# A four-layer hybrid decoder trunk: order and form of the first norm, start of the input loads, and the rank of the next task's norm

## The edit

The first task's norm and the final norms no longer take the path with VectorE's adds: every square goes to TensorE by itself. The scheduler is told about twice the bytes for the first third's loads, so that it takes them to land later. The loads of the second third wait for block 0 of GB, those of the last third for the first convolution output (Y 6, block 0), both in the first task. CW is loaded ahead of all else. The next task's norm gets a larger handicap for its squares and adds (14 for 8), its root (14 for 0) and its scalings (9 for 1).

```diff
--- before.py
+++ after.py
@@ -26,7 +26,8 @@
 MSW = 8 * 384
 PIECES = ((0, 8), (8, 8), (16, 6))
 POOLS = {"ps": 8, "tmp": 13, "rf": 2, "rm": 2, "f": 4, "m": 2}
-CLS_IN = 8.0
+CLS_IN = 14.0
+CLS_NRM = 9.0
 CLS_EV = -3.0
 MIX_TILES = 186
 FFN_TILES = 610
@@ -461,9 +462,9 @@
             return (lambda: bank(out_v, n), [(lambda kc=kc: wv()[:, kc, col:col + w], lambda kc=kc: nrm(buf, kc, b, n),
                                               [sk, ("N", buf, kc, b)]) for kc in range(ks)], [out_v])
 
-        def sums(chunks, n, src, keys, after=(), copy=False, cls=0.0):
-
-            if len(chunks) == 8 and T2:
+        def sums(chunks, n, src, keys, after=(), copy=False, cls=0.0, paired=True):
+
+            if len(chunks) == 8 and paired:
                 bk, sqs = Val("ps"), []
                 acc = [Val("tmp"), Val("tmp")]
                 for c0 in range(0, 8, 2):
@@ -501,12 +502,12 @@
                 cur[0].w += w * n * COL
             return bk
 
-        def rstd(bk, n, inv_n, kind):
+        def rstd(bk, n, inv_n, kind, cls=0.0):
             rb = Val(kind)
             P.add("act", [(lambda e: e.activation(rbt(rb, n), bank(bk, n), AF.Ln, bias=EPSC[:, 0:1], scale=inv_n),
                            [("EPSC",)], [bk, rb], [], None, 1),
                           (lambda e: e.activation(rbt(rb, n), rbt(rb, n), AF.Exp, scale=-0.5), [], [rb], [], None, 1)],
-                  0.55 + 0.0015 * n, pos=cur[0].pos(), tab="lnexp", alloc=[rb])
+                  0.55 + 0.0015 * n, pos=cur[0].pos(), tab="lnexp", alloc=[rb], cls=cls)
             return rb
 
         def scaled(rb, chunks, n, src, keys, gcol, dst, dstkeys, cls):
@@ -525,14 +526,14 @@
 
             def keys(c):
                 return ("H", t, c, b)
-            bk = sums(list(range(8)), n, src, keys, after, cls=cls)
-            rb = rstd(bk, n, 1.0 / D, kind)
+            bk = sums(list(range(8)), n, src, keys, after, cls=cls, paired=task > 0 and not final)
+            rb = rstd(bk, n, 1.0 / D, kind, cls)
             if final:
                 scaled(rb, list(range(8)), n, src, keys, lambda c: VEC[:, DEPTH * NVL + c:DEPTH * NVL + c + 1],
                        lambda c: src(c, 1), keys, 0.0)
             else:
                 scaled(rb, list(range(8)), n, src, keys, lambda c: vcol(l, goff, c),
-                       lambda c: nrm(buf, c, b, n), lambda c: ("N", buf, c, b), 1.0)
+                       lambda c: nrm(buf, c, b, n), lambda c: ("N", buf, c, b), CLS_NRM if cls else 1.0)
 
 
         def mixer(task):
@@ -545,7 +546,8 @@
             for b in range(nb):
                 hnorm(task, b, 0, "rm", after, cls=CLS_IN if task else 0.0)
             if t == 0:
-                dma(CW[:], cw[l], 32000, writes=[("CW",)])
+                if task:
+                    dma(CW[:], cw[l], 32000, writes=[("CW",)])
                 dma(LNB[:], lnb[l], 393000, writes=[("LNB",)])
                 dma(WSA[:], wsA[l], 25000, writes=[("WSA",)])
                 dma(BSP[:], bsP[l], 196000, writes=[("BSP",)])
@@ -951,6 +953,7 @@
                             reads=[("H", t, k0 + k, b) for k in range(4)])
 
 
+        dma(CW[:], cw[0], 32000, writes=[("CW",)])
         dma(VEC[:], vec, 100000, writes=[("VEC",)])
         cur[0] = Stream(-1.0, 1.0, 1.0)
         pool(lambda e: e.memset(ONES[:], 1.0), 128, [], [("ONES",)])
@@ -976,12 +979,12 @@
 
 
         for k in range(NTASK + 1):
-            if k < NT:
-                for b, (g0, n, _) in enumerate(THIRDS[k]):
-                    w = 4 if k else 2
+            for t in ((0,), (1, 2), ())[min(k, 2)]:
+                for b, (g0, n, _) in enumerate(THIRDS[t]):
+                    w = 4 if t else 2
                     for k0 in range(0, 8, w):
-                        dma(H[:, k0:k0 + w, g0:g0 + n], xin[:, k0:k0 + w, g0:g0 + n], 512 * w * n,
-                            writes=[("H", k, k0 + c, b) for c in range(w)], after=[("G", 0, 1)] if k else [])
+                        dma(H[:, k0:k0 + w, g0:g0 + n], xin[:, k0:k0 + w, g0:g0 + n], (512 if t else 1000) * w * n,
+                            writes=[("H", t, k0 + c, b) for c in range(w)], after=(None, [("G", 0, 0)], [("Y", 6, 0)])[t] if t else [])
             if k < NTASK:
                 cur[0] = Stream(k + MSTART, MLEN, MIX_TILES * width(k) * COL)
                 mixer(k)
```

## What the kernel has to compute

```python
a = rmsnorm(h, g_mix); z = a @ w_in          # columns for groups A, B and C
y_a = gate_b * dwconv3(gate_c * xa)
y_b = gelu(u) * (causal(w_s) @ layernorm(gelu(v)) + b_s)      # 128-token chunks
y_c = silu(layernorm(dwconv31(c_in1 * sigmoid(c_in2)) + b))
h += concat(rmsnorm(y_a), rmsnorm(y_b), rmsnorm(y_c)) @ w_out
h += (silu(f @ w_gate) * (f @ w_up)) @ w_down  with f = rmsnorm(h, g_ffn)
h += sigmoid(rmsnorm(h, g_ple) @ w_ple_gate) * (p @ w_ple_proj)
...
y = rmsnorm(h, g_final)                      # after the fourth layer
```

## The kernel as it stood

| what | value |
|---|---|
| measured time, median of 3 (lowest to highest) | 3370.72 us (3369.08 to 3371.53) |
| profiled execution: its own time / span of the core shown | 3370.0 us / 3368.6 us |
| TensorE (PE) busy over the span | 3238.8 us, 96% |
| VectorE (DVE) / ScalarE (ACT) busy | 1922.0 us / 1645.5 us |
| PE busy in 0 to 200 us | 140.66 us |
| PE busy in 3200 to 3368 us | 142.84 us of 168 |
| share of the DMA engines in 60 to 80, 80 to 100, 160 to 200 us | 0.86, 0.23, 1.02 |
| PE waits, 240 to 3330 us: for DMA of Y<-GB, for DVE's TMP (the norm's adds) | 16.8 us, 14.2 us |

### One profiled run, no edit

The page is one execution under the profiler, slowest core; times in us unless marked ns, Lnnn a source line. Parts: engine busy times, 40 slices in busy tenths (PEclk is TensorE's granted clock), DMA queues, the critical chain, the costliest instruction groups (busy, mean ns, idle before and its releaser), DMA issues.

```text
span 3368.6 us, 65137 instructions; the slowest of 8 cores (3354.7 to 3368.6 us)
## 1 busy us (share of the span) xinstructions
PE 3238.8 (96%) x22388; PEld 2026.6 (60%) x22388; DVE 1922.0 (57%) x3789; ACT 1645.5 (49%) x2518; POOL 789.3 (23%) x1172
## 2 busy tenths in 40 slices
PE   5889999999999999999999999999999999999997
PEld 2455556666665555665666565666666566566674
DVE  4824664583583575466466458357447546845835
ACT  5533555355366364355546635536445644553613
POOL 2020232232122123122213213222312311221312
PEclk9999999999999999999999999999999999999998
DMA  6476566766667557667666565765666755676684
GB/s 158 78 144 104 91 121 121 100 117 114 108 108 130 95 90 141 107 103 127 104 117 126 98 101 90 140 110 98 130 110 102 137 91 103 126 138 102 115 145 95
DMA packets 149327, 381.91 MB, mean 113 GB/s; under 512 B 20880, under 2 KB 73232, under 8 KB 149008
## 3 DMA queue, kind: packets, MB, share of 16 engines
q0 software_dynamic: 92864, 330.28, 58.6%
q1 hardware_dynamic: 56144, 47.47, 4.8%
HBM read 673.71 MB, written 12.78 MB: 204 GB/s over the span
## 4 chain that ended last, share of the span: by engine, by line
PE 89%; DMA 4%; DVE 3%; SPq 2%; issue 1%; ACT 1%; POOL 0%; DVEq 0%; ACTq 0%; POOLq 0%
PE PS L413 84%; DMA Y<-GB 2%; PE PS L622 2%; PE PS L497 1%; DVE NRM L514 1%; SPq L609 1%; SPq L401 1%; PE PS L482 1%; DMA MSLOT<-w_mix 1%; DMA FSLOT<-w_ffn 1%; DVE TMP L476 1%; PE PS L764 1%; DMA BSP<-bsP 0%; DVE TMP L936 0%; DMA H<-xin 0%
## 5 line engine op out<-in xcount | busy, mean ns | idle before, releaser
L413 PE MATMUL PS<-NRM,FSLOT 128*128 128x384 bf16 (+1 forms) x9984 | 1633.9, 318 | 10.4 <-DVE TMP L936 4.0
L413 PEld LDWEIGHTS PS<-NRM,FSLOT 128*128 128x128 bf16 x9984 | 975.9, 98 | 580.9 <-issue 32.3
L413 PE MATMUL PS<-NRM,MSLOT 128*128 128x384 bf16 (+1 forms) x4608 | 782.5, 319 | 12.1 <-DVE NRM L514 11.1
L413 PE MATMUL PS<-ACTB,FSLOT 128*128 128x384 bf16 (+1 forms) x4608 | 766.9, 317 | 1.2 <-DMA FSLOT<-w_ffn 0.5
L405 POOL DMA_DIRECT2D FSLOT<-w_ffn x468 | 254.1, 543 | 1590.7 <-PE PS L413 1466.5
L413 PEld LDWEIGHTS PS<-NRM,MSLOT 128*128 128x128 bf16 x4608 | 451.7, 98 | 279.9 <-issue 24.4
L891 DVE TENSOR_TENSOR ACTB<-TMP,PS 128x384 bf16<-128x384 f32 (+1 forms) x528 | 276.8, 530 | 589.3 <-PE PS L413 513.9
L413 PEld LDWEIGHTS PS<-ACTB,FSLOT 128*128 128x128 bf16 x4608 | 446.7, 98 | 262.5 <-issue 8.9
L889 ACT ACTIVATE TMP<-PS 128x384 f32<-128x384 f32 (+1 forms) x528 | 244.5, 472 | 595.7 <-PE PS L413 512.2
L910 DVE TENSOR_TENSOR H<-H,PS 128x384 f32<-128x384 f32 (+1 forms) x576 | 303.1, 530 | 300.8 <-PE PS L413 297.1
L472 ACT ACTIVATE TMP<-H 128x768 bf16<-128x768 f32 (+1 forms) x312 | 245.4, 804 | 229.0 <-DVE H L910 114.3
(11 more groups left out here) (86 smaller groups left out, 1924.7 us busy)
## 6 DMA issues: line engine op xcount, KB each, us to landing
FSLOT<-w_ffn POOLq DMA_DIRECT2D x420, 512.0 KB, 6.5
MSLOT<-w_mix POOLq DMA_DIRECT2D x84, 768.0 KB, 8.5
MSLOT<-w_mix POOLq DMA_DIRECT2D x36, 512.0 KB, 6.0
FSLOT<-w_ffn POOLq DMA_DIRECT2D x48, 384.0 KB, 4.6
Y<-GB SPq DMA_DIRECT2D x128, 103.0 KB, 10.9
y<-H SPq DMA_DIRECT2D x10, 768.0 KB, 10.8
H<-xin SPq DMA_DIRECT2D x6, 768.0 KB, 16.1
Y<-GB SPq DMA_DIRECT2D x32, 144.0 KB, 10.8
```

Of the source, the lines that this page charges most:

```text
L413: ops.append((lambda e, out_f=out_f, l_=l_, r_=r_, i=i, n=len(pairs): e.matmul(out_f(), l_(), r_(), start=(i == 0), stop=(i == n - 1)), li ...
```

## Timing with the edit

The edit saved 0.64% of the run time.

The changed kernel takes 3350.84 us against 3370.72 us before, each the median of five executions; the ratio is 0.9936 (95% interval 0.9919 to 0.9953), so it is faster by 0.6%.

What follows compares the result with a forecast made beforehand. The prediction took TensorE to bound nearly the whole kernel, with only its idle time to win. Terms of -6 -10 -5 +4 +3 made about -14 us, with block 1's part -17: 3354 us, range 3341 to 3367.

Steps and rivals of the forecast that it cites:

- three gains: TensorE idle time to be won: 6 us at the start, 10 us at the last third's loads, 5 us at group norms.
- Start: Kernel start: block 0's root can begin near 16.5 us instead of running at 22.97, 6 us off.
- 3 more for block 1: Kernel start: a little more off for block 1, taking the sum from about -14 to -17 us.
- Loads of the last third in the first task instead of the second: Second task: TensorE waits 12.4 us for a shifted copy; loads begun in the first task take 10 us off.
- crowding charge of 4: First task, 30 to 80 us: three loads crowd weights and shifted copies, engines already 86% busy or more; 4 us added.
- the way to a slower kernel: Early loads block first-task shifted copies as in the second, and later norms stall TensorE: 3382 us; slower 0.05.
- Group norms of the first task: First task: TensorE waits 4.33 and 7.72 us during the next norm; its stepping back saves perhaps 5 us.
- In the later tasks such waits are few: Later tasks: few TensorE waits like the first task's at group norms; no gain counted.
- the handicap was a risk there: Eleven following tasks: later norms may come late enough to stall TensorE 1 to 2 us each.
- More matmuls: Final norms and first task's sum: six more matmuls for each of eight norms, 0.16 us each, about 4 us added.
- the last norm gives back 1: Last norm: returns 1 us of the about 4 us for more matmuls, leaving +3.

## Looking back

### Why the sum came out right, and for which reasons it should not have

The forecast was 3354 us and the measured time is 3350.84 us. That is luck in the main: one of three gains came as forecast, the others did not, and errors in both directions cancelled. In what follows, a stretch is the time from one task's first feed-forward matmul to the next task's, given as the median of the eight cores.

**The main cause.** What makes the changed kernel faster is the larger handicap of the next task's norm, the time that the scheduler adds to an operation's ready time before it takes the lowest, and in it above all the reciprocal root's. Put into the old kernel alone, a root handicap of 8 (equal to that of the squares, instead of 0) gave a ratio of 0.9914 (0.9894 to 0.9934), 3343 to 3346 us. The whole handicap alone gave 3345.55 and 3343.29 us. Each of the other three parts alone gave nothing or a loss: early loads 1.0027 (1.0006 to 1.0048), the first task's norms 1.0007 (0.9995 to 1.0019), the final norms 1.0005 (0.9991 to 1.0018). And with everything but the handicap the kernel took 3361.54 and 3367.17 us, some 15 us more than with it. The root's handicap was not taken out of the changed kernel by itself, and no run parts the squares' handicap of 14 from 8.

**The chain.** A task's norm is made for two blocks of columns. Before, the root of block 0 went ahead of block 1's last three squares on ScalarE, with a table load of 1.28 us each way, block 1's last adds on VectorE stood behind block 0's eight scalings, and the two roots ran 12.9 us apart; with the root late 4.6 us. Block 1's part of group C's gate product (GB) then came 5.7 us earlier in the stretch, and so did its shifted copies, the DMAs that bring it to Y for the wide convolution, for which TensorE had waited 3.8 to 6.3 us at the beginning of layers two, three and four. With the root late alone the three stretches that hold these beginnings lost 22 us together (772.4 to 750.5 us), and in the changed kernel 17 us (to 755.4). The root of block 0 comes 2.5 us later in the stretch for it, which costs nothing: TensorE has feed-forward work meanwhile.

**A wait costs more than its length.** In the kernel before, the trace's windows on core 4 show the granted clock at 0.83 in the 20 us that hold that wait, and at 1.00 on both sides (columns: window, length, then busy us of PE, PEld, DVE, ACT and POOL with counts, PEclk, DMA share, GB/s):

```profile
745.00:765.00 20.00, 20.00 (x158) 12.86 (x157) 4.56 (x10) 5.67 (x12) 3.09 (x7) 1.00 0.88 179
765.00:785.00 20.00, 15.78 (x114) 9.62 (x113) 7.99 (x19) 9.69 (x19) 7.03 (x8) 0.83 0.44 85
785.00:805.00 20.00, 20.00 (x186) 13.12 (x185) 8.25 (x18) 9.26 (x16) 7.68 (x9) 1.00 0.71 120
```

A mean of 0.83 in such a window is a part of it at the lower of the two levels, 1.2 GHz, from within the idle time on (from 768.78 us, with the work going on at 770.11). By the clock records, TensorE's work in each of these stretches lost 2.1 to 2.5 us in this way, and nothing once the wait was gone. So 5 us of waiting came back as 7. The Trainium skill says in "TensorE: Matmul & The Clock Gate" (Part 1: The HAM clock gate) that the clock is at 1.2 GHz after idling and at 2.4 GHz once the engine has been busy; the trace agrees, with the 32 matmuls of a convolution taking 2.75 us right after the wait and 1.48 us in full work (at 756.92 us on the same core).

**Step by step.**

- *Start: block 0's root no longer waits behind a square of block 1, 6 us off and 3 more for block 1.* Wrong. The root did move, from 21.5 to 15.8 us in the median of the cores, but the first projection came later, 27.4 us against 23.6. The step that failed took the root for the only thing ahead of the projection. TensorE's program has the sums of both blocks ahead, so block 1's data set the start, and they land no sooner. Which instruction an engine that works in a fixed order holds next was not asked.
- *Loads of the last third in the first task instead of the second, 10 us off, for a crowding charge of 4.* The 10 us are real: the stretch with the second task's mixer fell from 285.7 to 275.1 us. But the charge was mis-sized: with the early loads alone the first task grew by 23 us. Some 11 us of it are the very wait that the prediction named as the way to a slower kernel, loads ahead of the first task's shifted copies: TensorE's second convolution waits 11.6 us for them with the early loads alone and 10.4 in the changed kernel, as against 10.7 for the wait removed in the second task. Of the rest, a part came because the scheduler placed the second task's squares before their data were there; their sums stood on TensorE at 51 us (core 1). In the changed kernel they stand at 102 us, and without its handicap at 100, so it is the first norm's new form with its larger byte count that puts them back; which of these two was not parted. The first task is then only 4.8 us longer, and 8 without the handicap. And the loads are not needed for the 10 us: the handicap alone shortened the same stretch to 274.3 us, its scalings alone to 274.9, because the convolutions then stand later in TensorE's program and the copies have landed.
- *Group norms of the first task, 5 us off because the next norm steps back.* Not seen. The handicap alone left the first task at 158.8 us against 157.7. Between 95 and 135 us TensorE's waits on core 0 add up to 13.0 us before, 11.7 with the handicap alone and 14.3 in the changed kernel.
- *"In the later tasks such waits are few", and the handicap was a risk there.* This is the step that mattered, and it was wrong. The table of the kernel before had 16.8 us of waits for shifted copies from 240 to 3330 us, in three waits, and the prediction made no term of them: it took them as no concern of the handicap. They gave 17 us of gain in the changed kernel.
- *More matmuls, 4 us, of which the last norm gives back 1.* Mis-sized on both sides and nearly even. There are 72 more, in twelve norms and not eight. At the end the gain was 5.5 us, since VectorE's adds of the last block had stood behind eight scalings of the other (a wait of 7.1 us, and 3.4 in the changed kernel). The stretch before it lost 4.9 us.

So the terms for the first task (-6 for the start, -3 for block 1, -5 for the group norms, +4 for crowding, -10 together) came out as +4.8, and an unclaimed 17 us took their place.

What the estimate left out is the scheduler's rule of which operation goes next. The root's old handicap of 0 looks like a good choice, since a root is short and much hangs on it. But it cuts through the other block's squares and puts a table load there. The Trainium skill gives a switch of tables in "ScalarE: Activation LUTs" (What ACT_TABLE_LOAD costs) as 1283 ns for the load and about 1380 ns more for a drain. Here the trace agrees on the load, 1.28 us, and differs on the rest: the load starts 0.02 us behind the ACTIVATE before it, and the next ACTIVATE starts 1.29 us after the load's start (721.01 to 722.30 us, root late), with no further gap.

### What to carry to other kernels

When a list scheduler has two independent chains of the same form on one engine, try handicaps that are equal for the stages of a chain or grow slowly. Here a late stage with a much better rank than an early one pulled the two chains apart, and the second one's consumers paid. Before summing a change of priorities, look at what each engine holds next in its program, and go through all waits of the bounding engine in the whole run, not only at the place that the change speaks of, and ask of each which chain it ends. Loads moved earlier in a queue also move ahead of something: here they moved a wait of 10.7 us from the second task to 10.4 us in the first. And test the parts of a bundled change alone: here one number gave a ratio of 0.9914 (0.9894 to 0.9934), and everything together 0.9936 (0.9919 to 0.9953).

### What was unexpected of the hardware

First, what a wait in full work costs. In the stretches that hold the beginning of a layer TensorE was idle for 4.9 to 5.6 us (median of the cores), and they shortened by 6.8 to 7.6 us when the wait went; the rest was work done at 1.2 GHz behind it.

Second, how long the queue that issues the small copies can take for them behind large loads. SyncE's queue in the kernel before, core 4 (start us, us, the issues counted):

```profile
149.54 5.73 SPq L609 DMA_DIRECT2D Y<-GB  x8
155.38 17.49 SPq L401 DMA_DIRECT2D H<-xin  x4
173.07 22.72 SPq L609 DMA_DIRECT2D Y<-GB  x8
```

Eight issues of shifted copies take 5.73 us ahead of the four input loads and 22.72 us behind them. The 22.72 us hold no wait for GB, whose last part was written at 162.64 us: one single issue lasts 14.84 us, where those ahead of the loads last 0.54 to 0.70. TensorE could go on with the convolution only at 200.46 us. With the handicap alone it was the same, one issue of 13.69 us behind the input loads. What holds the queue was not tested; with the loads gone from there, in the kernel with the early loads alone, single issues still took up to 4.06 us.
